# Final norm tiles every four units, and the last two down units run half by half

### Which function is being tuned?

```python
def expert_choice_moe(x, w_router, w_gate, w_up, w_down):
    ...
    aff = jax.nn.softmax((xt @ w_router).astype(jnp.float32), axis=-1)
    gates, idx = lax.top_k(aff.T, cap)
    xs = xt[idx]

    def expert(args):
        xe, wg, wu, wd = args
        return (jax.nn.silu(xe @ wg) * (xe @ wu)) @ wd

    ys = lax.map(expert, (xs, w_gate, w_up, w_down))
    ys = ys * gates[..., None].astype(ys.dtype)
    out = jnp.zeros_like(xt).at[idx.reshape(-1)].add(ys.reshape(-1, D))
    return out.reshape(B, L, D)
...
        x = layer_norm(DEEPNORM_ALPHA * x + mix, ln1_g[l], ln1_b[l])
        ffn = expert_choice_moe(x, w_router[l], w_gate[l], w_up[l], w_down[l])
        x = layer_norm(DEEPNORM_ALPHA * x + ffn, ln2_g[l], ln2_b[l])
```

### What does the change do?

The ten tiles of the final norm are taken every four units. The tenth tile's scale and shift by the norm's weights goes from GpSimd to VectorE, and its store from the end of ScalarE's stream into the loop. The last two down units wait for both of their splits and then run the first 512 output columns of both, then the second 512. VectorE adds the first half and takes its statistics behind a semaphore of its own, then the second half.

```diff
--- before.py
+++ after.py
@@ -72,7 +72,7 @@
 FIRST_UNITS = 5
 BEFORE_GATHER = 10
 
-FIN_AT = [16, 20, 25, 29, 34, 38, 43, 47, 52, 56]
+FIN_AT = [16, 20, 24, 28, 32, 36, 40, 44, 48, 52]
 
 
 def relative_rows():
@@ -262,7 +262,7 @@
         s_ys, s_scat = sem("ys_ready"), sem("scattered")
         s_acc = [sem(f"acc_in{i}") for i in range(FIN_RING)]
         s_fst, s_frs, s_norm, s_fin = sem("fin_stats_done"), sem("fin_rstd"), sem("normalised"), sem("fin_ready")
-        s_fin_last = sem("fin_last_ready")
+        s_first_half = sem("last_first_half_done")
         s_ln2, s_out = sem("ln2_in"), [sem(f"out_stored{i}") for i in range(FIN_RING)]
         s_rows15, s_res15, s_lfin = sem("last_rows_in"), sem("last_rows_out"), sem("last_ready")
 
@@ -859,6 +859,20 @@
                                                 start=f == 0 and (h_part, w_part) == (HI, HI), stop=f == FT - 1 and h_part == LO)
                 last.then_inc(s_unit, 1)
 
+            def last_two_down():
+
+                e, out = EXPERTS - 1, pair(EXPERTS - 1, NC)
+                for half in range(2):
+                    for f in (FT - 2, FT - 1):
+                        slot = (e * UNITS + GU_UNITS + f) % SPLIT
+                        for h_part, w_part in ((HI, HI), (HI, LO), (LO, HI)):
+                            last = nc.tensor.matmul(psum[:, out[half], :], h_parts[:, h_part, f, :],
+                                                    w_parts[:, w_part, slot, half * 512:half * 512 + 512],
+                                                    start=False, stop=f == FT - 1 and h_part == LO)
+                    if half == 0:
+                        last.then_inc(s_first_half, 1)
+                last.then_inc(s_unit, 2)
+
             def short_down(e, end):
 
                 first = BATCH_ENDS[BATCH_ENDS.index(end) - 1] + 1 - GU_UNITS
@@ -880,7 +894,9 @@
                     pe.wait_ge(s_lo, e * UNITS + u + 1)
                     if u < GU_UNITS:
                         gate_up(e, u)
-                    else:
+                    elif (e, u) == (EXPERTS - 1, UNITS - 1):
+                        last_two_down()
+                    elif (e, u) != (EXPERTS - 1, UNITS - 2):
                         down(e, u - GU_UNITS)
                     if u in TURN_AT:
                         hidden_transposes(e, TURN_AT.index(u))
@@ -1120,10 +1136,7 @@
                                      bias=nmr[:, i:i + 1], scale=rstd[:, i:i + 1]).then_inc(s_norm, 1)
 
             def store(i):
-                if i < TILES - 1:
-                    act.wait_ge(s_fin, i + 1)
-                else:
-                    act.wait_ge(s_fin_last, 1)
+                act.wait_ge(s_fin, i + 1)
                 act.dma_start(token_rows(out_prompt, out_sample, i), fin[i % FIN_RING]).then_inc(s_out[i % FIN_RING], 16)
 
             def unit_high(n):
@@ -1157,8 +1170,6 @@
                         normalise(FIN_AT.index(u - 4))
                     if e == EXPERTS - 1 and u - 11 in FIN_AT:
                         store(FIN_AT.index(u - 11))
-            store(TILES - 1)
-
 
         @block.vector
         def _(dve):
@@ -1538,7 +1549,7 @@
                         xs_low(e + 1)
                     if e == EXPERTS - 1 and u in FIN_AT:
                         final_stats(FIN_AT.index(u))
-                    if e == EXPERTS - 1 and u - 8 in FIN_AT[:-1]:
+                    if e == EXPERTS - 1 and u - 8 in FIN_AT:
                         final_affine(FIN_AT.index(u - 8))
 
 
@@ -1568,13 +1579,18 @@
             link(ins)
             last_stats(xs_p, CAP_P, mv[0:CAP_P, 1, :])
             last_norm(xs_p, CAP_P, 1, TILES + 1)
-            dve.wait_ge(s_unit, EXPERTS * UNITS)
             for half in range(2):
                 c = slice(512 * half, 512 * half + 512)
-                ins = nc.vector.scalar_tensor_tensor(xs[:, c], psum[:, pair(EXPERTS - 1, NC)[half], :], gates[:, 0, EXPERTS - 1:EXPERTS], xs[:, c],
-                                                     ALU.mult, ALU.add)
+                if half == 0:
+                    dve.wait_ge(s_first_half, 1)
+                else:
+                    dve.wait_ge(s_unit, EXPERTS * UNITS)
+                link(nc.vector.scalar_tensor_tensor(xs[:, c], psum[:, pair(EXPERTS - 1, NC)[half], :], gates[:, 0, EXPERTS - 1:EXPERTS],
+                                                    xs[:, c], ALU.mult, ALU.add))
+                ins = nc.vector.bn_stats(fin_stats[:, half, :], xs[:, c])
             link(ins)
-            last_stats(xs, CAP_S, mv[:, 0, :])
+            link(nc.vector.bn_aggr(mv[:, 0, :], fin_stats))
+            dve.sem_inc(s_fst, 1)
             last_norm(xs, CAP_S, 0, TILES + 2)
 
 
@@ -1672,10 +1688,6 @@
                 if 2 <= i < TILES - FIN_RING + 2:
                     pool.wait_ge(s_out[(i - 2) % FIN_RING], 16 * ((i - 2) // FIN_RING + 1))
                     fetch(i - 2 + FIN_RING)
-            t = fin[(TILES - 1) % FIN_RING]
-            pool.wait_ge(s_norm, TILES)
-            link(nc.gpsimd.tensor_tensor(t, t, ln2_g, ALU.mult))
-            nc.gpsimd.tensor_tensor(t, t, ln2_b, ALU.add).then_inc(s_fin_last, 1)
             final_rstd(TILES, 1, CAP_P).then_inc(s_frs, 1)
             for i in range(FIN_RING):
                 pool.wait_ge(s_out[i], 16 * ((TILES - i + FIN_RING - 1) // FIN_RING))
```

### Where does the old version spend its time?

One profiled execution on the slowest core, in us unless ns is written; L12 is line 12 of the kernel. 1 busy time (PEld: TensorE's weight loads), 2 busy tenths in 40 slices (PEclk: granted clock), 3 DMA queues, 4 the chain that ended last, 5 costly groups with the idle time before them and its releaser, 6 DMA issues.

```text
span 2739.1 us, 49551 instructions
## 1 busy us (share of the span) xinstructions
PE 2638.3 (96%) x20658; PEld 2064.0 (75%) x20658; DVE 1838.2 (67%) x2227; ACT 1558.9 (57%) x1989; POOL 229.6 (8%) x217
## 2 busy tenths in 40 slices
PE   8999899897699999999999999999999999999997
PEld 8898777686477777777777777777777777777765
DVE  4331388757867776776676677766776767767788
ACT  3102388622556666666666666666666666666663
POOL 0100122100000000000000000000000000000044
PEclk9999999998799999999999999999999999999998
DMA  5000233333668797888787797878787787878895
GB/s 186 31 32 16 64 91 101 98 123 127 243 253 306 279 310 277 290 297 298 269 304 279 265 318 280 287 289 293 282 312 279 279 280 283 309 272 286 298 344 208
DMA packets 298972, 646.50 MB, mean 236 GB/s; under 512 B 22868, under 2 KB 72468, under 8 KB 298708
## 3 DMA queue, kind: packets, MB, share of 16 engines
q1 hardware_dynamic: 288092, 610.95, 62.0%
q0 software_dynamic: 9024, 26.87, 3.6%
q10 hardware_dynamic: 1632, 5.51, 0.5%
HBM read 607.34 MB, written 26.28 MB: 231 GB/s over the span
## 4 chain that ended last, share of the span: by engine, by line
PE 92%; DVE 5%; issue 2%; ACT 1%; DMA 1%; POOL 0%; DVEq 0%; SPq 0%; ACTq 0%; POOLq 0%
PE banks L857 17%; PE banks L549 14%; PE banks L814 12%; PE banks L815 12%; PE banks L816 12%; PE banks L833 11%; PE banks L870 5%; PE banks L669 2%; PE banks L680 2%; PE banks L845 1%; DVE w_parts L1189 1%; PE banks L643 1%; PE banks L661 1%; PE banks L784 0%; DVE scored L1264 0%
## 5 line engine op out<-in xcount | busy, mean ns | idle before, releaser
L1189 DVE TENSOR_TENSOR w_parts<-raw_units,w_parts 128x1024 fp32r<-128x1024 f32 x1056 | 1272.4, 1227 | 445.6 <-ACT w_parts L1133 412.6
L1133 ACT CAST w_parts<-raw_units 128x1024 fp32r<-128x1024 f32 x1056 | 1101.8, 1052 | 540.1 <-PE banks L816 245.5
L814 PE MATMUL banks<-w_parts,xs_parts 128*128 128x512 f32 x1408 | 562.3, 399 | 4.3 <-DVE w_parts L1189 4.0
L815 PE MATMUL banks<-w_parts,xs_parts 128*128 128x512 f32 x1408 | 549.9, 391 | 0.0
L816 PE MATMUL banks<-w_parts,xs_parts 128*128 128x512 f32 x1408 | 549.8, 390 | 0.0
L857 PE MATMUL banks<-w_parts,h_parts 128*128 128x512 f32 x2112 | 498.3, 393 | 0.7 <-DVE w_parts L1189 0.7
L857 PEld LDWEIGHTS banks<-w_parts,h_parts 128*128 128x128 f32 x2112 | 391.4, 188 | 90.9 <-issue 10.2
L814 PEld LDWEIGHTS banks<-w_parts,xs_parts 128*128 128x128 f32 x1408 | 264.8, 188 | 82.5 <-issue 25.5
L833 PE MATMUL banks<-raw_units,xs_short 128*32 128x256 f32 (+1 forms) x6144 | 317.5, 362 | 0.0
L816 PEld LDWEIGHTS banks<-w_parts,xs_parts 128*128 128x128 f32 x1408 | 264.6, 188 | 57.0
L815 PEld LDWEIGHTS banks<-w_parts,xs_parts 128*128 128x128 f32 x1408 | 265.1, 188 | 51.3
(11 more groups left out here) (204 smaller groups left out, 2126.2 us busy)
## 6 DMA issues: line engine op xcount, KB each, us to landing
raw_units<-in_w_gate SPq DMA_DIRECT2D x352, 512.0 KB, 8.8
raw_units<-in_w_up SPq DMA_DIRECT2D x352, 512.0 KB, 9.6
raw_units<-in_w_down SPq DMA_DIRECT2D x352, 512.0 KB, 8.0
win_raw<-in_w_in SPq DMA_DIRECT2D x10, 1024.0 KB, 5.4
relT<-rel_bias SPq DMA_DIRECT2D x8, 960.0 KB, 4.6
x_rows<-x SPq DMA_DIRECT2D x10, 512.0 KB, 2.7
acc_rows<-ax SPq DMA_DIRECT2D x10, 512.0 KB, 2.8
fin<-acc_rows POOLq DMA_DIRECT2D x10, 512.0 KB, 7.7
```

What stands on the lines that cost most here:

```text
L814: nc.tensor.matmul(out, xs_parts[:, HI, k, :], w_hi, start=k == 0, stop=False)
L815: nc.tensor.matmul(out, xs_parts[:, LO, k, :], w_hi, start=False, stop=False)
L1133: nc.scalar.copy(w_parts[:, HI, n % SPLIT, :], raw[:, n % RING, :]).then_inc(s_hi, 1)
L1189: return nc.vector.tensor_tensor(out, whole, high.bitcast(F32), ALU.subtract)
```

### What were the times without the change?

| what | value |
|---|---|
| profiled execution | 2740.92 us, span 2739.1 us |
| PE (TensorE) | 2638.3 us busy, 96% |
| DVE (VectorE) | 1838.2 us busy, 67% |
| ACT (ScalarE) | 1558.9 us busy, 57% |
| POOL (GpSimd) | 229.6 us busy, 8% |
| L1189, the low-part pass, 128x1024 on DVE | 1227 ns mean |
| PE in 2610 to 2720 us | 104.54 us busy of 110 |
| DVE in 2610 to 2720 us | 105.42 us busy of 110 |
| TensorE clock granted, 2676 to 2708 us | 1.00 |

### What was predicted before the run?

The prediction took TensorE and VectorE as nearly full in the last expert, with VectorE setting the very end. With 1.7 us won and 1 us lost it forecast no measurable change, 2741.8 us, range 2737.5 to 2746.5.

### What happened to the run time?

The kernel needs nearly the same time, 0.16% more.

The kernel with the change takes 2745.11 us, median of 20 runs (2743.70 to 2750.04), beside 2740.33 us for the kernel before, also 20 runs, of which one stands far apart at 3831.86 us and is left out of the ratio. The medians are 4.8 us apart; the ratio is 1.0016 with a 95% interval of 1.0010 to 1.0023, about 4.4 us slower and more than chance would give. The profiled execution took 2744.66 us, its span 2742.9 us.

The account below looks back on a forecast made before the run.

Parts of the forecast that it names:

- 1.7 us won at the end: End of the last expert: VectorE gains 4.1 us, takes on about 2.45 us, and is free for sample rows 1.7 us earlier.
- 1 us lost to the ring: Refills of tiles 4 to 9: VectorE may wait 0 to 1 us for each; 1 us taken back in all.
- slower case: Over 0.2% slower, chance 0.08: refills 1.2 us late on six tiles, 7 us reaching TensorE, end about 2748.5 us.
- the ring's turn against its gap: Final norm's buffers: eight units, about 15 to 16 us, from affine passes to statistics; store and refill need about 16.
- 2.8 us from running dry: Last expert, during waits for tiles 4 to 9: TensorE has some 2.8 us before it runs out of work.
- one scale and shift that moves ahead of unit 60: Last expert: one affine pair more on VectorE before unit 60, counted with the refill waits in 1 us lost.
- The tail: Very end: VectorE sets the time, starting sample rows at 2723.45; without GpSimd's two passes it is free at 2721.8.
- the halves hide nothing: Last two down units: VectorE is free only after TensorE's end, so halves hide nothing and cost what whole pieces did.
- VectorE busy 105.42 us of 110: Last expert: VectorE is nearly full, as is TensorE with 104.54 us busy of 110.

### Why was the prediction wrong?

**The main cause.** The kernel became 4.4 us slower because the final norm's tiles at every fourth unit leave the ring of four buffers too little time: VectorE waits for two refills (1.79 and 3.40 us), its splits and multiplies for TensorE queue behind these waits, and TensorE stands still. The new spacing alone, put on the kernel before, costs as much as the whole change (ratio 1.0019, interval 1.0010 to 1.0028). With the old spacing and all else of the change the kernel is slightly faster than before (0.9990, 0.9981 to 0.9999). With the new spacing kept and only VectorE's wait for the refills taken away, the loss is gone (0.9994, 0.9985 to 1.0003, with the refills left out; 1.0002, 0.9993 to 1.0011, with the refills issued to rows that nobody reads).

**What was forecast.** The prediction was for no change that can be measured: 1.7 us won at the end, 1 us lost to the ring, 2741.8 us from a kernel before at 2742.56. The measured 2745.11 us lies within its range of 2737.5 to 2746.5, but that is partly luck. The 2742.56 was the median of three runs, and twenty give 2740.33; with the same steps from there the range would have ended near 2744.3. The kernel got slower by 4.4 us where 0.7 was to be won. (For its slower case, its own terms, 7.2 us passed on and 1.7 won, add up to 2748.1 and not to 2748.5.)

**The step that failed: the ring's turn against its gap.** The prediction set eight units, 15 to 16 us, between a tile's scale and shift and the statistics of the tile that takes its buffer, against 16 us for store and refill, and took 0 to 1 us of wait per refill and 1 us of loss in all. Both sides were mis-sized. The gap measured 14.4 us at tile 5 and 14.2 at tile 8: in the new list the statistics of a tile and the scale and shift of the tile two before share a unit, with the statistics first, so one pair of passes of about 2.4 us drops out of the gap. The turn was taken from one store and a median landing, and the late turns were longer: tile 8's took 8.6 us until GpSimd saw the store done and 9.0 us more to land, 17.6 us together; tile 5's 8.1 and 8.1; tile 9's, 9.1 and 7.0, was in time only because the wait at tile 8 had held up VectorE. The other three turns took 6.5 to 12.2 us. A wait is paid by the longest turns, not by the mean one: the two came to 5.2 us.

**The wait reached TensorE whole.** At the transposes after tile 8's wait TensorE idled 5.04 us. With no refill waited for it idled 1.52 us at the same place, so the 3.40 us wait added 3.5 us: since statistics, a scale and shift and a split stood in the queue between the wait and the small multiply that TensorE needed, nothing took the wait up. With only the order in the shared unit swapped, scale and shift ahead of the statistics, store and refill took nearly as long (17.3 us against 17.6), but the gap grew from 14.2 to 16.7 us; the wait at tile 8 fell from 3.40 to 0.59 us, and the kernel took 2743.00 us, ratio 1.0004 (0.9995 to 1.0013).

**TensorE's clock added to it.** Behind the idle time of 5.04 us the granted clock was lower. The stretches of the kernel after: before the transposes, behind them, and then (columns: length, busy time of TensorE, its weight loads, VectorE, ScalarE, GpSimd, granted clock, DMA share, GB/s):

```profile
2684.00:2690.00 6.00, 0.96 (x5) 0.48 (x5) 5.37 (x9) 1.09 (x2) 3.95 (x4) 0.94 1.03 414
2690.00:2696.00 6.00, 6.00 (x24) 5.04 (x25) 5.96 (x8) 4.79 (x6) 0.84 (x1) 0.77 1.02 414
2696.00:2715.00 19.00, 19.00 (x159) 14.06 (x158) 18.90 (x19) 11.64 (x14) 3.57 (x3) 1.00 0.45 175
```

A mean of 0.77 is part of the stretch at 1.2 GHz and the rest at 2.4. The 24 matmuls between these transposes and the next take 6.4 us, where the kernel before needs 5.6 us: 0.8 us on top of the idle time. With the refills left out TensorE idled only 1.5 us at this place, and the clock stayed at 1.00:

```profile
2689.50:2695.50 6.00, 6.00 (x30) 5.00 (x31) 5.96 (x8) 4.61 (x6) 0.80 (x1) 1.00 1.03 416
```

**The denser work had no term of its own.** The prediction put TensorE 2.8 us from running dry and named one scale and shift that moves ahead of unit 60. But TensorE runs dry earlier. With no refill to wait for, its last prompt batch is still 2.5 us later than before (it starts 106.7 us after the start of the last expert's first prompt batch, against 104.2), 1.2 us of it by unit 31. After the whole change it starts at 112.9, 8.8 us later than before: these 2.5 us and 6.2 more. In the trace, 4.3 of the 6.2 come at the two refills, with the clock behind them. The other 1.9 are there before any refill is waited for: 0.7 from one idle time of 0.85 us, and 1.2 from a lower clock (0.53 against 0.73 with the refills left out) in the 6 us behind a 4 us idle time that every kernel here has. One trace cannot say how regular these 1.9 us are. With the new list alone on the kernel before they are absent, and the batch starts at 112.2, 5.5 us later than with the refills left out.

**The tail was right.** VectorE, not TensorE, set the end of the kernel before, and GpSimd's two passes were in its way: five splits took 10.16 us beside them and 5.76 us without. The Trainium skill, "SBUF — State Buffer", section "Who interferes with whom", says that a VectorE instruction with two SBUF inputs contends with a GpSimd instruction that reads SBUF; the splits have two such inputs, and these 4.4 us agree with it. The forecast was 1.7 us for the sample rows; with the old spacing they came 2.3 us earlier by the trace, and the median was 1.8 us lower. That the halves hide nothing held too: VectorE reached the sample rows at 2727.06, and TensorE's second half ended at about 2727.1, so the halves saved a tenth of a us, because the 6.7 us of prompt rows take about as long as TensorE's last five units (7.1 us). With the tenth tile on VectorE as the only change, and no halves (2737.84 us, ratio 0.9993), the tail is as short (12.9 us from the last prompt batch to the sample rows in both).

**Why 8.8 us became 4.4.** In the kernel before, VectorE reached the sample rows 15.0 us after the last prompt batch began, 3.4 us later than that batch allows; in the kernel after it is 11.5 us, bound by TensorE. The tail's slack took up these 3.4 us, and 5.3 us of the 8.8 reached the sample rows by the trace; the times show 4.4. The prediction's case for slower had this path, late refills passed on through a full VectorE to TensorE, but with 7 us spread over six tiles and a chance of 0.08. What happened is that path at a smaller size: 5.2 us on two tiles, with the clock and the denser work on top, and the slack of the tail taken off. The prediction's own figure, VectorE busy 105.42 us of 110, said that little of a wait could be taken up.

### What carries over to other kernels?

Before work of a side task is packed closer, set the time of a full turn of its buffers (store, release, refill, landing) at its slowest against the new gap, not at its median, and work out the gap from the order of the instructions and not from the number of units alone. Then look at which queue the wait stands in: here a wait in front of the splits that feed TensorE was paid by TensorE in full. Where two steps of such a ring share a unit, try the one that releases a buffer first (here it lengthened the gap by 2.5 us). Elementwise passes on GpSimd beside a VectorE that sets the end can be worth moving to VectorE even when it is full: here they cost it 2.45 us and gave back 4.4.

### What did the hardware show?

The transfers were slower than their size suggests. The page's DMA issues of the kernel after (KB each, median us from issue to landing):

```profile
fin<-acc_rows POOLq DMA_DIRECT2D x10, 512.0 KB, 6.9
y_sample<-fin ACTq DMA_DIRECT2D x8, 512.0 KB, 4.9
y_prompt<-fin ACTq DMA_DIRECT2D x2, 512.0 KB, 6.2
```

The same 512 KB took from 2.6 to 9.0 us to land. Long landings went with busy DMA engines and short ones with idler engines: the refills of 8.1 and 9.0 us stand in stretches with a DMA share of 1.07 and 1.03, those of 3.5 and 3.6 us in stretches with 0.49 and 0.43. That the stream of weights in the same engines is the reason is likely, but no run changes that stream alone. The Trainium skill, "DMA: Bandwidth & Descriptors", section "Anatomy of one DMA — SWDGE (gpsimd) path", gives about 2.0 us plus the bytes at 436 GB/s for one transfer, by which 512 KB would be an estimate of 3.2 us; the two shortest refills come near it, the two longest take over twice as long.

An idle time of 1.5 us before the transposes left TensorE's granted clock at 1.00; behind 5.04 us, and behind 2.27 us in the run with the swapped order, it was 0.77 and 0.72 in the 6 us that followed. Behind the idle time of 4.04 us in the middle of the expert it was 0.53 in the kernel after and 0.72 in the kernel before. So the longer idle time did not bring the lower clock.
